# Differential attention heads: combination, square and row sum as a step of their own in VectorE's order

**Profile.** The page is one execution under the profiler, slowest core; times in us unless marked ns, Lnnn a source line. Parts: engine busy times, 40 slices in busy tenths (PEclk is TensorE's granted clock), DMA queues, the critical chain, the costliest instruction groups (busy, mean ns, idle before and its releaser), DMA issues.

```text
span 3165.0 us, 48784 instructions; the slowest of 8 cores (3159.1 to 3165.0 us)
## 1 busy us (share of the span) xinstructions
PE 3031.2 (96%) x16784; PEld 1521.7 (48%) x17100; DVE 1545.3 (49%) x2432; ACT 1070.1 (34%) x1906; POOL 674.7 (21%) x603
## 2 busy tenths in 40 slices
PE   5889899999989999999999999999999999999998
PEld 2446566666555444444444444444444444444444
DVE  6767655555553115765666222255666650001555
ACT  4576666666674222122222111122222221112111
POOL 4412200000001331122222111122222221111333
PEclk8999999999999999999999999999999999999999
DMA  8221211010233678544544789854544448986853
GB/s 216 83 59 36 50 23 35 20 35 9 59 93 128 196 186 197 117 89 85 92 82 90 150 169 198 164 95 82 93 82 92 83 85 181 193 174 176 214 164 109
DMA packets 90783, 354.62 MB, mean 112 GB/s; under 512 B 9424, under 2 KB 17872, under 8 KB 74544
## 3 DMA queue, kind: packets, MB, share of 16 engines
q0 software_dynamic: 28768, 177.68, 33.0%
q1 hardware_dynamic: 61776, 173.81, 17.2%
HBM read 459.92 MB, written 68.68 MB: 167 GB/s over the span
## 4 chain that ended last, share of the span: by engine, by line
PE 86%; DVE 5%; issue 3%; ACT 2%; DMA 2%; POOL 0%; DVEq 0%; ACTq 0%; SPq 0%; POOLq 0%
PE psall L789 31%; PE psall L841 18%; PE psall L737 7%; PE psall L857 7%; PE psall L602 6%; PE psall L687 3%; PE psall L622 3%; PE psall L668 3%; PE psall L769 3%; DMA arena<-xT 1%; DVE arena L1112 1%; PE psall L868 1%; DVE arena L1159 1%; DMA arena<-w_down 1%; PE psall L611 1%
## 5 line engine op out<-in xcount | busy, mean ns | idle before, releaser
L789 PE MATMUL psall<-arena 128*128 128x512 bf16 x4500 | 986.6, 379 | 5.4 <-ACT arena L1002 0.6
L789 PEld LDWEIGHTS psall<-arena 128*128 128x128 bf16 x4592 | 449.3, 98 | 542.6 <-issue 1.2
L841 PE MATMUL psall<-arena 128*128 128x512 bf16 x2760 | 607.8, 380 | 8.1 <-DMA arena<-w_down 5.1
L602 PE MATMUL psall<-arena 128*128 128x512 bf16 x1520 | 455.9, 382 | 10.9 <-DVE arena L1112 8.6
L841 PEld LDWEIGHTS psall<-arena 128*128 128x128 bf16 x2816 | 276.1, 98 | 339.6 <-issue 9.2
L1002 ACT ACTIVATE arena<-psall 128x512 f32<-128x512 f32 x246 | 146.8, 597 | 663.8 <-PE psall L789 660.1
L957 ACT ACTIVATE arena<-psall 128x512 bf16<-128x512 f32 (+3 forms) x640 | 320.4, 533 | 138.3 <-PE psall L668 60.8
L1353 DVE TENSOR_TENSOR arena<-psall,arena 128x512 f32<-128x512 f32 x64 | 41.2, 686 | 510.8 <-PE psall L841 494.5
L687 PE MATMUL psall<-arena 128*128 128x129 bf16 x2176 | 226.5, 220 | 2.9 <-DVE arena L1184 1.8
L857 PE MATMUL psall<-arena 128*128 128x512 bf16 x1004 | 224.9, 379 | 1.1
L1051 ACT ACTIVATE arena<-arena,cstt 128x1024 bf16<-128x1024 f32 x32 | 36.7, 1148 | 558.6 <-DVE arena L1353 558.6
(11 more groups left out here) (164 smaller groups left out, 3280.0 us busy)
## 6 DMA issues: line engine op xcount, KB each, us to landing
arena<-hbuf SPq DMA_DIRECT2D x96, 512.0 KB, 9.6
arena<-w_gate POOLq DMA_DIRECT2D x44, 1024.0 KB, 8.0
arena<-w_up POOLq DMA_DIRECT2D x44, 1024.0 KB, 8.0
arena<-w_down POOLq DMA_DIRECT2D x64, 704.0 KB, 8.8
hbuf<-arena SPq DMA_DIRECT2D x64, 512.0 KB, 7.4
arena<-w_in POOLq DMA_DIRECT2D x17, 1024.0 KB, 8.2
arena<-xT SPq DMA_DIRECT2D x16, 1024.0 KB, 9.8
arena<-xT SPq DMA_DIRECT2D x32, 512.0 KB, 5.9
```

The source lines that it names most:

```text
L602: mm = pe.matmul(ps[b], lhsT=wB[wi % 3][:, k, c0:c0 + 128], rhs=uT[:, k, tc * 512:tc * 512 + 512], start=k == 0, stop=k == 15)
L789: mm = pe.matmul(ps[bank], lhsT=weights[:, k0 + k, c0:c0 + 128], rhs=u[:, k, :], start=first and k == 0, stop=done and k == 7, skip_group_ ...
L841: mm = pe.matmul(ps[bb[t]], lhsT=wd[q % 3][:, f % 22, :], rhs=aT[:, f, t * 512:t * 512 + 512], start=f == 0, stop=f == NF - 1)
```

**Old kernel.**

| | before |
|---|---|
| time, median of 3 runs | 3171.88 us (3164.76 to 3466.34) |
| the profiled execution's own time | 3166.56 us |
| its span on the slowest core | 3165.0 us (cores 3159.1 to 3165.0) |
| TensorE busy | 3031.2 us, 96% |
| VectorE busy | 1545.3 us, 49% |
| ScalarE busy | 1070.1 us, 34% |
| GpSimd busy | 674.7 us, 21% |
| chain that ended last | PE 86%, DVE 5%, issue 3%, ACT 2%, DMA 2% |

**Computes.**

```python
def diff_attention(q, k, v, lam, slopes):          # per 128-query block
    sc = jnp.einsum('bqhcd,bkhcd->bhcqk', qblk, k) * scale
    sc = jnp.where(dist >= 0, sc - slopes[:, None, None, None] * dist, -jnp.inf)
    pr = jax.nn.softmax(sc, axis=-1)               # (B,H,2,BLOCK,S): two maps
    attn = pr[:, :, 0] - lam * pr[:, :, 1]
    return jnp.einsum('bhqk,bkhe->bqhe', attn, v32)

od = diff_attention(qd, kd, vd, lam, slopes_diff)
yd = (rms_norm(od, g_sub[i]) * (1.0 - lam_init)).reshape(b, s, W_DIFF_V)
h = h + jnp.concatenate([ya, yd], axis=-1) @ w_out[i]
```

**Patch.** The three operations on the second map behind its evacuation (combination, square, row sum) become the step `ocomb`, placed 1800 planned ns behind `out`; the step `orstd` follows 3200 planned ns behind `ocomb`, where it stood 4000 behind `out`. The instructions, their operands and their number stay as they are.

```diff
             if j == 4 * c + 3:
                 self.step('out', i, h, c, m)
                 if m == 1:
-                    self.later(4000, lambda: fin1(c))
+                    self.later(1800, lambda: fin0(c))
+
+        def fin0(c):
+            self.step('ocomb', h, c)
+            self.later(3200, lambda: fin1(c))
 
         def fin1(c):
             self.step('orstd', h, c)
...
                         dst = atb[o % 2] if m == 0 else od[o % 2]
                         dve.tensor_tensor(out=dst, in0=O[:, :, 0:128], in1=wide(r4, 128), op=ALU.mult).then_inc(s_oev, 1)
                         nev += 1
-                        if m == 1:
-                            w.wait_ge(s_oev, nev)
-                            dve.scalar_tensor_tensor(out=dst, in0=dst, scalar=drv[:, 3:4], in1=atb[o % 2], op0=ALU.mult,
-                                                     op1=ALU.add).then_inc(s_od, 1)
-                            w.wait_ge(s_od, o + 1)
-                            w.wait_ge(d_yst[0], 64)
-                            dve.tensor_tensor(out=sqd, in0=dst, in1=dst, op=ALU.mult).then_inc(s_odq, 1)
-                            w.wait_ge(s_odq, o + 1)
-                            dve.reduce_sum(out=smc(8 + o % 8), in_=sqd, axis=AX.X).then_inc(s_osum, 1)
+                    elif kind == 'ocomb':
+                        o = p[1] * 4 + p[2]
+                        dst = od[o % 2]
+                        w.wait_ge(s_oev, 64 + 2 * o + 2)
+                        dve.scalar_tensor_tensor(out=dst, in0=dst, scalar=drv[:, 3:4], in1=atb[o % 2], op0=ALU.mult,
+                                                 op1=ALU.add).then_inc(s_od, 1)
+                        w.wait_ge(s_od, o + 1)
+                        w.wait_ge(d_yst[0], 64)
+                        dve.tensor_tensor(out=sqd, in0=dst, in1=dst, op=ALU.mult).then_inc(s_odq, 1)
+                        w.wait_ge(s_odq, o + 1)
+                        dve.reduce_sum(out=smc(8 + o % 8), in_=sqd, axis=AX.X).then_inc(s_osum, 1)
```

**Estimate beforehand.** The prediction took TensorE to bound the heads' stage (busy 96.67 of 100 us). From 3171.9 us it took about 4 us, a quarter of 14.5 us of waits, and nothing for the last head's end: 3168 us, range 3154 to 3182.

**Outcome.** The kernel needs nearly the same time, 0.37% less.

| | before | after |
|---|---|---|
| median of 9 runs each | 3171.88 us | 3157.16 us |
| ratio, with its 95% interval | | 0.9963 [0.9951, 0.9975] |
| the profiled execution's own time | 3166.56 us | 3161.04 us |
| its span on the slowest core | 3165.0 us | 3159.5 us |
| median span of the cores of each die | 3160.9 and 3161.9 us | 3149.2 and 3150.7 us |

The change makes the kernel faster, by 0.37% or 11.7 us (3168 us times 0.0037). The ratio compares only runs in which no die ran at a lower clock, where the kernel before took 3168 us in the median; the two medians of the table take in the other runs as well and lie 14.7 us apart. The span of one and the same core fell by 4.1 us (core 3) to 15.6 us (core 0) between the two profiled executions.

The account below looks back on a forecast made before the run.

Parts of the forecast that it names:

- the largest wait to be won: TensorE's head-norm sums (L611) waiting for VectorE's split (L1121): 9.1 us in 13 waits, none over 1.0 us.
- The term that was mis-sized: TensorE's waits for split (9.1 us), transposition's copy (3.6) and evacuation (1.8): 14.5 us, a quarter credited, 3 to 4 us.
- The term that was missing: ScalarE's reciprocal root and the exponentials behind it, where heads 6 and 7 meet: the prediction credited no gain there.
- The prediction's strongest way to a slower kernel: Three operations land just ahead of needed splits or norm factors; 32 blocks cost 1.0 us each, 3204 us; no separate chance.

**Why the prediction was right, and its sum a third of what was measured.**

**The main cause.** VectorE works through its list in order. Before the change, once in each of heads 0 to 6, a split that TensorE's head-norm sums need next (VectorE's cast and subtraction, which cut the squares into two bf16 parts) stood directly behind 2.1 us of combination, square and row sum, which TensorE does not need soon. On one and the same core TensorE stood 8.9 us in 13 waits for splits (9.1 us on the slowest core); these seven made up 6.1 us of it, and the other six, 2.8 us, were for splits behind a chunk's normalisation. After the change it stands for none. With the three operations moved alone, every other engine's list left as it was, the seven waits went and the six stayed, the kernel took 0.9980 of the time before (6.3 us less), and heads 0 to 5 went from 488.6 to 482.25 us, nearly all of the 6.6 us that the whole change gives there. The Trainium skill, Perfetto Trace Analysis, section "Tensor Engine Instruction (MATMUL, LD_WEIGHTS)", says that VectorE, ScalarE and GpSimd execute strictly in the order of their queues; the trace agrees: a 0.42 us cast, whose input ScalarE had finished 2.7 us earlier, starts only as the row sum ahead of it ends (581.8 us).

**Where the prediction held.** It said that TensorE sets the time in this stage (96.67 of 100 us busy), that VectorE counts only where TensorE waits for it, and that the largest wait to be won is the one for the split. It forecast 3168 us with a range of 3154 to 3182 and a small gain; 3157.16 us was measured, the gain 11.7 us instead of 4. That the time fell inside the range owes something to the range's width, 28 us, more than twice the whole gain.

**The term that was mis-sized.** The prediction added 14.5 us of waits that the change could touch (for the split, for the transposition's copy and for the evacuation), and credited a quarter, since the three operations "will now stand ahead of other splits instead". They hold up no split now: in 6 of 32 chunks a split still comes next behind them (14 before), and in each of the six VectorE first idles for the split's own input. On the slowest core the 9.1 us for splits went to nothing, those for the transposition's copy went from 3.6 to 1.3, and the price was the wait for the evacuation, up from 1.8 to 6.1 us. Together 14.5 became 7.4: half went, not a quarter, or 7 us.

**The term that was missing.** The prediction took nothing for ScalarE. In TensorE's waits before stood one of 2.9 us for an exponential, at the seam where the last head, 7, follows head 6. There ScalarE stood 2.53 us at the reciprocal root for the row sum, with ready exponentials behind it. After the wait TensorE's granted clock was at the lower of its levels for some 3.5 us (0.93 on average over 25 us; (1 - 0.93) x 25 us is 1.75 us lost at most). After the change neither is there, and all of TensorE's waits for exponentials together fell from 7.2 to 4.5 us on the slowest core. The change gains 4.6 us in heads 6 and 7, and there its two halves give more together than their sum: the three operations moved alone gained nothing there (0.15 us more), the later root, normalisation and transposition alone gained 2.3, both 4.6. Each half alone turns the wait into another one: with the operations moved alone the wait for the exponentials grew to 3.88 us, with the later steps alone TensorE stood 1.59 us for the split instead. In head 7 the later steps alone also left a 0.91 us wait of TensorE for VectorE's product on the embedding's Gram matrix, which stood behind the three operations; with both it is gone.

**What was taken wrongly on the way.** The first explanation of the gain was that the moved operations act in heads 0 to 5 and the later steps at the seam. It was wrong: with the root, the normalisation and the transposition later and the three operations left behind the evacuation, heads 0 to 5 took 5.4 us less, since the later transpositions shift the planner's deal so that the split comes ahead of the evacuation. And one single root (of the last chunk of head 6, with its normalisation and transposition) does not carry the seam: placed later alone it gave 1.5 us of the stage and no measurable time (0.9998 [0.9988, 1.0007]); with the three operations moved as well, heads 6 and 7 gained 2.2 us, and the clock still fell.

**What stays open.** Of the 4.6 us in heads 6 and 7, the 2.94 us wait and the fall of the clock are seen to go; how much each later step contributes was not taken apart beyond these runs, as every shift re-deals the list around it.

**The other side.** The prediction's strongest way to a slower kernel, that each of 32 chunks might cost TensorE a further 1.0 us, to 3204 us, did not come about. What came nearest were the waits for the evacuation, 12 in place of 6 and none over 0.8 us.

**What to carry to other kernels.**

On an engine that works in order, look at what stands ahead of the instruction that the bottleneck waits for, not at the engine's busy share: VectorE was half idle and still held TensorE up, and 2.1 us of work in each of 32 chunks, for which TensorE did not wait, was worth 6 us in all by its place alone. Follow a wait for a chain one engine further: a short reciprocal root on ScalarE that waits for VectorE also holds the exponentials behind it. Where a planner deals the order by a clock, a moved step re-deals its neighbours; keep the other engines' lists fixed once to see which part of a gain is the move's.

**What the runs showed of the hardware.**

TensorE's clock fell behind waits of 2.94, 3.88 and 2.52 us at the seam (granted clock 0.93 over 910 to 935 us, on core 0), and did not behind waits of up to 1.59 us there (1.00). Before the change, from 929.8 to 933.5 us, it was 0.54; a matmul of 512 columns took 0.43 us to the next start there and 0.22 us right after, and is recorded with 0.64 us and 0.38 us. The Trainium skill, TensorE: Matmul & The Clock Gate, section "What's actually happening", knows two clock states of 1.2 and 2.4 GHz, the lower after idleness; the rows agree with that: half pace behind the 2.94 us wait, full pace again from 933.5 us on.

The idle time in the records overstates what it is worth to remove a wait: with one root later alone the 2.94 us wait and the low clock went, and the two heads got only 1.5 us shorter, because the next wait in line (1.59 us for the split), which had been hidden under the first, came out.
